# The last third of a modulation product moves from attention to the end of the input projection

## What was changed

The eight chunks of the last third run behind the projection slices 10, 11 and 12 (three, two and three chunks), into the same PSUM bank as the other thirds. GpSimd loads all of them, and loads the bias of the last third early, into the place of the first third's. VectorE adds the bias ahead of the last multiplication with the gate, before attention. SyncE asks for the first expert's weights as soon as the chunks are used, then stores the modulation, and asks for `wout` behind that; only the second expert's weights stay where they were.

```diff
@@ -160,8 +160,6 @@
         prm = row("prm", [40, P], "r", 66784)
         stt_in = row("stt_in", [32, W], "r", 67296)
         b_row = row("b_row", [P, 2, 512], "y", 4 * NT * 4)
-        m_sb2 = row("m_sb2", [P, 512], "r", 32768)
-        b_row2 = row("b_row2", [P, 512], "r", 34816)
         cT = row("cT", [P, KD, 32], "r", 96448)
         mT = row("mT", [P, 2, KD, NC], "r", 97472)
         qT = row("qT", [P, FW, NT], "r", 71744)
@@ -437,28 +435,23 @@
                     sp.dma_start(md[:, c0:c0 + 512], rows_[32 * g:32 * g + NC, :]).then_inc(m_stored, 16)
 
             store_modulation(1, m_sb[:, 1, :])
+            sp.wait_ge(ada_used, 3 * KD)
+            load_a(0)
+            store_modulation(2, m_sb[:, 0, :])
             sp.wait_ge(ylru, FW)
-            sp.wait_ge(m_stored, 16 * 4)
+            sp.wait_ge(m_stored, 16 * 8)
             sp.dma_start(wout[:, :, :], A["w_out"][0].rearrange("(f p) n -> p f n", p=P)).then_inc(wout_in, 16)
-
-            for j in range(3 * KD - 4, 3 * KD):
-                sp.wait_ge(ada_used, j - 3)
-                sp.dma_start(ada[:, j % 4, :], wa[:, j % KD, 4096:6144]).then_inc(ada_in[j % 4], 16)
-            store_modulation(2, m_sb2)
 
             sp.wait_ge(sO_stored, 2)
             sp.wait_ge(state_done, 16 * 8)
             sp.wait_ge(cache_done, 16 * 3)
-            sp.wait_ge(m_stored, 16 * 8)
             for n, i in enumerate((2, 4, 3)):
                 sp.dma_start(mod[:, n, :], m_dram[NS:NC, i, :].broadcast_to((P, D))).then_inc(mod_in, 16)
             sp.dma_start(mod[:, 3, :], A["ln1_g"].broadcast_to((P, D))).then_inc(mod_in, 16)
             sp.dma_start(mod[:, 4, :], A["ln1_b"].broadcast_to((P, D))).then_inc(mod_in, 16)
 
-            sp.wait_ge(ada_used, 24)
             sp.wait_ge(win_ps, 2 * len(ORDER))
-            for i in range(2):
-                load_a(i)
+            load_a(1)
 
             sp.wait_ge(ss_sum_ps, 1)
             for n, i in enumerate((2, 4, 3)):
@@ -623,7 +616,7 @@
                                A["b_ada"].rearrange("a (r j n) -> a r j n", r=3, j=4)[:, 0:2, j, :].broadcast_to((NC, 2, 512))).then_inc(brow_in, 16)
 
             wa = A["w_ada"][0].rearrange("(p k) n -> p k n", k=KD)
-            for j in range(KD, 3 * KD - 4):
+            for j in range(KD, 3 * KD):
                 pool.wait_ge(ada_used, max(j - 3, KD))
                 if j == KD:
                     for g, a in enumerate(("w_rg_a", "w_rg_x")):
@@ -631,17 +624,16 @@
                         for n in range(2):
                             pool.dma_start(wrg[64 * n:64 * n + 64, g, :, 64 * n:64 * n + 64], wv[n]).then_inc(wrg_in, 16)
                 pool.dma_start(ada[:, j % 4, :], wa[:, j % KD, (j // KD) * 2048:(j // KD + 1) * 2048]).then_inc(ada2_in[j % 4], 16)
+                if j == KD + 3:
+                    pool.wait_ge(m_ready, 1)
+                    for g in range(4):
+                        pool.dma_start(b_row[32 * g:32 * g + NC, 0, :],
+                                       A["b_ada"].rearrange("a (r j n) -> a r j n", r=3, j=4)[:, 2, g, :].broadcast_to((NC, 512))).then_inc(brow_in, 16)
                 if j == 2 * KD:
                     pool.wait_ge(cT_ps, 1)
                     pool.memset(kTz[:, :, :, :], 0.0).then_inc(kz_zero, 1)
                     pool.memset(qz[:, :, :], 0.0).then_inc(kz_zero, 1)
-            def late_bias_and_states():
-
-                pool.wait_ge(win_ps, 2 * len(ORDER))
-                link(pool.memset(b_row2[:, :], 0.0))
-                for j in range(4):
-                    pool.dma_start(b_row2[32 * j:32 * j + NC, :],
-                                   A["b_ada"].rearrange("a (r j n) -> a r j n", r=3, j=4)[:, 2, j, :].broadcast_to((NC, 512))).then_inc(brow_in, 16)
+            def states():
 
                 pool.wait_ge(vt_ready, 4)
                 rows_ = tails[:, :, :].rearrange("r f p -> r (f p)")
@@ -663,7 +655,7 @@
                     pool.tensor_scalar(Pm[b % 3][:, h, keys], Pm[b % 3][:, h, keys], rden[:, b % 2, h:h + 1], None,
                                        ALU.mult).then_inc(P_ready, 1)
                 if b == 0:
-                    late_bias_and_states()
+                    states()
 
             pool.wait_ge(mod_in, 16 * 5)
             for rows_, n, got in ((mod, P, None), (smod, NS, smod_in)):
@@ -1058,11 +1050,11 @@
                 dve.wait_ge(ada_used, KD * (r + 1))
                 if r != 1:
                     dve.wait_ge(brow_in, 16 * (4 if r == 0 else 8))
-                bank, bias, to = (B[7], b_row2, m_sb2) if r == 2 else (B[4], b_row[:, r, :], m_sb[:, r, :])
-                link(dve.tensor_tensor(to[:, :], bank[:, :], bias[:, :], ALU.add))
+                to = m_sb[:, r % 2, :]
+                link(dve.tensor_tensor(to, B[4][:, :], b_row[:, r % 2, :], ALU.add))
                 plus = {0: (64, 128), 1: (0, 64), 2: (0, 128)}[r]
                 for p0 in range(plus[0], plus[1], 64):
-                    dve.tensor_scalar(to[p0:p0 + 64, :], to[p0:p0 + 64, :], 1.0, None, ALU.add).then_inc(m_ready, 1)
+                    dve.tensor_scalar(m_sb[p0:p0 + 64, r % 2, :], m_sb[p0:p0 + 64, r % 2, :], 1.0, None, ALU.add).then_inc(m_ready, 1)
 
             modulation(0)
             for g in range(4):
@@ -1164,6 +1156,7 @@
             for n in range(2):
                 link(dve.tensor_scalar(ps[:, n, :], ps[:, n, :], sv[:, 6, n:n + 1], None, ALU.mult))
                 dve.tensor_scalar(pnm[:, n, :], bsel[:, n, :], ps[:, n, WIN:WIN + 1], None, ALU.mult).then_inc(sP_ready, 1)
+            modulation(2)
             times_gate(3)
 
             def mask_rows(b):
@@ -1250,8 +1243,6 @@
                         dve.tensor_scalar(yT[:, f, :], yT[:, f, :], par[:, 32 + f:33 + f], None, ALU.mult).then_inc(yg_ready, 1)
                 if b >= 2:
                     store_O(b - 2)
-                if b == 3:
-                    modulation(2)
 
             dve.wait_ge(ss_sum_ps, 1)
             dve.tensor_scalar(rs[:, :], B[4][:, 0:264], 1.0 / W, RMS_EPS, ALU.mult, ALU.add).then_inc(ms_ready, 1)
@@ -1602,17 +1593,15 @@
 
                 for j in chunks:
                     r, k = j // KD, j % KD
-                    if r == 1 and k == 0:
+                    if r and k == 0:
                         pe.wait_ge(m_ready, r)
-                    if j >= 3 * KD - 4:
-                        pe.wait_ge(ada_in[j % 4], 32)
-                    elif r:
+                    if r:
                         pe.wait_ge(ada2_in[j % 4], 16 * ((j - KD) // 4 + 1))
                     else:
                         pe.wait_ge(ada_in[j] if j < 4 else yy_in[j - 4], 16)
                     w = ada[:, j % 4, :] if r else first[j]
                     for g in range(4):
-                        last = pe.matmul(B[7 if r == 2 else 4][32 * g:32 * g + 32, :], cT[:, k, :], w[:, g * 512:(g + 1) * 512],
+                        last = pe.matmul(B[4][32 * g:32 * g + 32, :], cT[:, k, :], w[:, g * 512:(g + 1) * 512],
                                          start=(k == 0), stop=(k == KD - 1))
                     last.then_inc(ada_used, 1)
 
@@ -1736,6 +1725,8 @@
                     lru_gate((q - 1) // 2, (q - 1) % 2)
                 if 1 <= q <= KD:
                     modulation([KD + q - 1])
+                if GELU_AT <= q < GELU_AT + 3:
+                    modulation(range(2 * KD + (0, 3, 5)[q - GELU_AT], 2 * KD + (3, 5, 8)[q - GELU_AT]))
 
             def scores(b):
 
@@ -1797,11 +1788,9 @@
                                      start=False, stop=True)
             last.then_inc(sO_ps, 1)
 
-            pe.wait_ge(m_ready, 2)
+            pe.wait_ge(m_ready, 4)
             for b in range(TT):
 
-                if b < 3:
-                    modulation(range(2 * KD + (0, 4, 6)[b], 2 * KD + (4, 6, 8)[b]))
                 if b == 0:
                     pe.wait_ge(sPT_ready, 3)
                     for n in range(2):
```

## The program it belongs to

```python
m = silu(c) @ w_ada + b_ada              # 9 rows x 6144: three thirds of 2048 columns
sh1, sc1, gt1, sh2, sc2, gt2 = split(m, 6)
h = x * (1 + sc1) + sh1                  # first third
z = h @ w_in                             # input projection, 1024 x 1792
y_lru = rg_lru(conv(z_x)) * gelu(z_gate)
y_att = window_attention(z_q, z_k, z_v)  # 4 blocks of 128 queries, 8 heads
mix = concat(rms(y_lru), rms(y_att)) @ w_out
x = layer_norm(alpha * x + (1 + gt1) * mix)      # gt1: second third
h = x * (1 + sc2) + sh2                          # sh2: second third, sc2: last third
x = layer_norm(alpha * x + (1 + gt2) * moe(h))   # gt2: last third
```

## The kernel as it stood

| | before |
|---|---|
| time, median of 3 | 614.56 us |
| profiled execution, span | 612.8 us |
| TensorE matmul busy | 481.9 us (79%) |
| VectorE busy | 226.3 us (37%) |
| ScalarE busy | 156.9 us (26%) |
| GpSimd busy | 117.8 us (19%) |
| chain: modulation matmuls (L1615) | 3% |
| chain: load of the chunks (`ada`) | 2% |

### One profiled run, no edit

The page is one execution under the profiler, slowest core; times in us unless marked ns, Lnnn a source line. Parts: engine busy times, 40 slices in busy tenths (PEclk is TensorE's granted clock), DMA queues, the critical chain, the costliest instruction groups (busy, mean ns, idle before and its releaser), DMA issues.

```text
span 612.8 us, 8765 instructions
## 1 busy us (share of the span) xinstructions
PE 481.9 (79%) x2936; PEld 258.7 (42%) x2937; DVE 226.3 (37%) x575; ACT 156.9 (26%) x339; POOL 117.8 (19%) x181
## 2 busy tenths in 40 slices
PE   1769999999988899986167873738888888788484
PEld 0437777788634344443152331313433334334221
DVE  0252533332687249898871111001111111111117
ACT  1211444451666302322010111011111111111224
POOL 5030002000085422022020222020222122222100
PEclk9969999999999899997557998779999999999867
DMA  7994783620391971128986799999999898999793
GB/s 276 400 351 181 248 298 113 230 74 0 113 406 60 384 210 68 70 106 337 405 320 267 288 421 420 420 421 419 420 401 419 359 417 314 409 419 297 189 199 140
DMA packets 48721, 172.99 MB, mean 282 GB/s; under 512 B 14953, under 2 KB 24225, under 8 KB 33311
## 3 DMA queue, kind: packets, MB, share of 16 engines
q1 hardware_dynamic: 39210, 150.74, 65.0%
q0 software_dynamic: 9136, 21.76, 9.7%
q10 hardware_dynamic: 340, 0.09, 0.1%
HBM read 162.07 MB, written 27.71 MB: 310 GB/s over the span
## 4 chain that ended last, share of the span: by engine, by line
PE 62%; DMA 16%; DVE 12%; issue 6%; ACT 2%; SPq 1%; POOL 0%; POOLq 0%; DVEq 0%
PE PB L1678 17%; PE PB L1953 15%; DMA wB<-in_w_up 9%; PE PB L1978 7%; PE PB L1848 6%; PE PB L1615 3%; DMA x_tok<-in_x_sample 3%; DMA y_dram<-ysam,sidx 2%; DMA ada<-in_w_ada 2%; PE PB L2004 2%; PE PB L1999 2%; PE PB L1747 1%; DMA parts<-y_dram 1%; PE PB L1776 1%; PE PB L1690 1%
## 5 line engine op out<-in xcount | busy, mean ns | idle before, releaser
L1953 PE MATMUL PB<-wA,XT 128*32 128x512 f32 x480 | 114.2, 629 | 47.8 <-DMA wB<-in_w_up 26.6
L1953 PE MATMUL PB<-wB,XT 128*32 128x512 f32 x480 | 114.0, 630 | 0.0
L1678 PE MATMUL PB<-hT,win 128*128 128x256 f32 (+1 forms) x448 | 104.2, 393 | 2.0 <-DVE hT L1081 2.0
L1678 PEld LDWEIGHTS PB<-hT,win 128*128 128x128 f32 x448 | 86.2, 195 | 22.6 <-issue 9.3
L1953 PEld LDWEIGHTS PB<-wA,XT 128*32 128x32 f32 x480 | 37.5, 115 | 117.7 <-issue 113.3
L1501 DVE SCALAR_TENSOR_TENSOR z<-silu_g,w_now,PB 128x256 f32<-128x256 f32 x15 | 7.2, 481 | 144.5 <-ACT silu_g L959 144.5
L1978 PE MATMUL PB<-wA,zT 128*32 128x512 f32 x240 | 55.3, 602 | 5.7 <-ACT zT L961 5.7
L1978 PE MATMUL PB<-wB,zT 128*32 128x512 f32 x240 | 55.3, 603 | 0.0
L1848 PE MATMUL PB<-wout,yT 128*128 128x512 f32 x112 | 48.8, 593 | 0.0
L959 ACT ACTIVATE silu_g<-PB 128x256 f32<-128x256 f32 x15 | 5.8, 384 | 137.9 <-PE PB L1953 137.9
L727 POOL COPY sidx<-idx_all 128x2 int32 (+1 forms) x15 | 2.7, 179 | 180.2 <-ACT ysam L968 138.5
(11 more groups left out here) (431 smaller groups left out, 672.1 us busy)
## 6 DMA issues: line engine op xcount, KB each, us to landing
wB<-in_w_gate SPq DMA_DIRECT2D x24, 1024.0 KB, 14.3
wB<-in_w_up SPq DMA_DIRECT2D x24, 1024.0 KB, 18.9
wB<-in_w_down SPq DMA_DIRECT2D x24, 1024.0 KB
ada<-in_w_ada POOLq DMA_DIRECT2D x12, 1024.0 KB, 7.1
ada<-in_w_ada SPq DMA_DIRECT2D x8, 1024.0 KB, 11.6
wA<-in_w_gate SPq DMA_DIRECT2D x8, 1024.0 KB, 15.6
wA<-in_w_up SPq DMA_DIRECT2D x8, 1024.0 KB, 18.7
wA<-in_w_down SPq DMA_DIRECT2D x8, 1024.0 KB
```

The lines of the kernel that those rows point to most:

```text
L1678: last = pe.matmul(B[(q % 2) * 2 + h][:, 0:cn], win[:, n % 3, k, col:col + P], hT[:, k, c0:c0 + cn], start=(k == 0), stop=(k == KD - 1))
L1953: last = pe.matmul(B[2][32 * g:32 * g + 32, :], XT[:, k, 32 * g:32 * g + 32], gu[:, :, k, :], start=(k == 0), stop=(k == KD - 1))
```

## Timing with the edit

The kernel now needs 0.97% more time.

The changed kernel took 620.06 us, median of nine runs (616.72 to 624.09), against 614.57 us before; the ratio is 1.0097, 95% interval 1.0075 to 1.0120. It is slower by about 6 us. The profiled execution has a span of 618.3 us (612.8 us before).

The account below looks back on a forecast made before the run. It took gapless TensorE to bound the projection and mostly VectorE's needed work to bound attention: 614.56 + 8.0 - 4.0 = 618.6 us. It predicted 618.5 us, with 8 chances in 10 between 613.5 and 621.5.

Parts of the forecast that it names:

- eight chunks add 8.0 us: Behind three projection slices, where TensorE has no gap: eight chunks at 1.00 us each, all on the chain.
- no load is waited for: In the projection: loads of the last four chunks find idle transfer engines and land before needed; no wait added.
- the load of 10.64 us on the chain of waits: In attention: the named chunk load was mostly covered, as VectorE did needed work for 18.71 of 21.00 us.
- attention gives back 4.0 us: In attention: estimate of 4.0 us off, from 5.67 us at most; ScalarE's and GpSimd's order keeps part.
- VectorE's three waits for TensorE: In attention: VectorE lost 1.24, 1.54 and 1.33 us to TensorE work standing behind modulation chunks.
- the addition of the bias and of one: In attention: VectorE lost 0.69 + 0.87 us to this addition, counted in the 5.67 us at most.
- the difference is handed through to the end: Behind attention: output projection starts with operands ready, expert weights follow the layer norms; the net difference reaches the kernel's end.
- the first expert's weights are not waited for in either place: Behind attention: the first expert's weights, now asked for earlier, were not waited for; no time counted.
- The strongest other side: In attention: load wait of 10.64 us falls out entire, chunks cost the same anywhere; 603.9 us; faster by over 0.2%: 0.16.

## Review

### Why the prediction held in direction and size, and which term was wrong

The main cause of the slowdown is the chunks' own time in a stage where TensorE has no gap. Behind the projection slices eight chunks took 7.13 us on the chain, and the stretch around them grew from 23.27 to 30.79 us. With the chunks cut to 16 of 512 columns, and every load, store and wait of the change kept, the kernel took 614.29 us, the time of before (614.57 us). With the change it took 620.06 us.

- **The prediction said eight chunks add 8.0 us and no load is waited for.** They added 7.5 us: chunks in a row cost 0.89 us each, a lone one 1.00 us, 7.13 us for eight, and two of the slices behind them took 7.21 in place of 7.02 us. No load wait appeared; the chain goes from slice to chunk to slice.
- **It said the load of 10.64 us on the chain of waits was mostly covered, because VectorE was busy 18.71 of 21.00 us while TensorE waited.** The outcome held. With the four late loads left out of the kernel before, attention fell from 45.05 to 43.28 us and the kernel from 614.3 to 612.07 us (ratio 0.9976, 0.9949 to 1.0003, so hardly clear of noise, but far from 603.9 us). What it said of TensorE was wrong: TensorE did not wait for 10.64 us. That piece runs from the moment when the buffer was free to the landing of the load; TensorE worked on other matmuls for 8.40 us of it and stood still for the chunk for 1.45 us, near the 1.8 us that came off. That VectorE's order sets the stage is seen in the changed kernel, which waits for no load there: its chain lies on VectorE from 176.16 to 190.01 us.
- **It estimated that attention gives back 4.0 us. This term was wrong:** it gave back 1.76 us. The estimate went by VectorE's three waits for TensorE, 4.11 us together, and the addition of the bias and of one, 1.56 us, and took it that most of this comes off. The addition did leave the stage, but of the waits only the first went; the others were 1.36 and 4.29 us in the changed kernel, 5.65 us together.

  The estimate did not ask what TensorE does once the chunks no longer fill its waits. TensorE waited 3.38 us in block 1 for ScalarE's copies, which stood behind a VectorE result, and the products with the values of blocks 1 and 2 then ran at a granted clock of 0.50 and 0.56, the lower of the levels 1.2 and 2.4 GHz for most of their time: 3.70 and 3.35 us in place of 1.94 us. Before, only the product of block 3 was slow (3.58 us). With other matmuls in these waits all three took 1.94 us at a clock of 1.00, and attention took 40.65 us, 2.64 us less than after the change although work was added. So the clock took part of what was expected. Its share is an estimate: the slow products lay 3.17 us above 1.94 us each after the change and 1.65 us before, so about 1.5 us of the missing 2.2 us are the clock's, and the other 0.7 us were estimated too high at any clock.

  The Trainium skill, "TensorE: Matmul & The Clock Gate", Part 1, states that the clock is low by default and that activity releases it. These traces agree in part: the same product of block 1 took 1.94 us where the wait had been filled and 3.70 us behind the empty one; but in the changed kernel the product of block 3 ran at 1.00 behind a wait of 1.81 us and that of block 2 at 0.56 behind one of 1.18 us, so the wait just ahead of a product does not tell by itself whether it is slow.
- **It said the difference is handed through to the end.** From the output projection to the end the two traces differ by 0.57 us. That they agree so closely is in part luck: over the traces of all eight kernels this stretch took 401.57 to 407.11 us.
- **It said the first expert's weights are not waited for in either place.** Asked for late again, the kernel took 621.9 us (ratio to before 1.0123, 1.0064 to 1.0182; with the whole change 1.0097): no time is seen in that part.
- **The strongest other side, 603.9 us, took the load wait as real for the whole stage and the chunks as equally dear in both places.** Both fell: the load was worth 1.8 us, and eight chunks' work added to attention of the changed kernel, in their old places, lengthened it by 0.31 us (43.60 against 43.29 us), or by about 1.7 us, an estimate, once it is counted out that one product ran slow there in place of two; behind the projection slices eight chunks took 7.13 us.

The median lay 1.6 us above the 618.5 us predicted, near the 2.2 us by which attention fell short of its estimate less the 0.5 us by which the chunks were cheaper. So the forecast came out closer than its worse term, as the two errors pull apart.

One thing stays open. With TensorE's waits filled the kernel took 613.71 us, some 6 us less than the changed kernel; 2.64 us of that are attention, and some 4 us lie in the first rounds of the expert loop (59.70 against 63.78 us). A shorter time there also came with matmuls added at the start (59.99 us) and with no instruction added, only the weights asked for late (60.81 us), and in neither did the whole kernel gain as much. What decides it was not found, nor does one trace of each kernel show how much of it changes from run to run; the verdict on the change does not hang on it, as the kernels before and after took 63.20 and 63.78 us there.

### What to carry to other kernels

Work of one engine is cheapest where that engine waits for others anyway: before moving it, compare the two places by that engine's idle time, not by the wait that the chain names. To price a load on the chain, look first at how long the engine behind it stood still, here 1.45 us of a piece of 10.64 us, and then at what the other engines do beside it; a VectorE busy for 18.71 of 21.00 us said that little would come back. And ask what remains to keep TensorE busy in the stage that the work leaves.

### What the runs showed of the hardware that was not expected

- Independent matmuls that fill TensorE's waits made a stage shorter: attention took 40.65 us with six groups of them added and 43.29 us without. Over these and three more runs of the changed layout attention was longer with more slow products: none 40.65 us, one 41.81 us, two 43.29 us, three 45.75 and 46.04 us. A run with eight groups ahead of blocks 0, 1 and 2 had one slow product and took 43.60 us, so where the matmuls are added counts as well.
- Which products were slow differed between runs whose attention has the same instructions: one, two or three of three. A single trace does not give the length of such a stage.
- The low clock came with and without traffic beside it: 0.50 at 431 GB/s in one product and 0.50 at 4 GB/s in another (the last product of the run with the late weights), and 1.00 at 437 GB/s where the waits were filled.
